# A hybrid diffusion layer on eight cores: token chunks asked for early on the sync engine's queue, with weight images, a moved bias load and padded queries

**Profiler page.** One profiled execution on the slowest core, in us unless ns is written; L12 is line 12 of the kernel. 1 busy time (PEld: TensorE's weight loads), 2 busy tenths in 40 slices (PEclk: granted clock), 3 DMA queues, 4 the chain that ended last, 5 costly groups with the idle time before them and its releaser, 6 DMA issues.

```text
span 848.9 us, 14318 instructions; the slowest of 8 cores (832.7 to 848.9 us)
## 1 busy us (share of the span) xinstructions
PE 747.3 (88%) x4740; PEld 410.3 (48%) x4740; DVE 466.2 (55%) x700; ACT 366.5 (43%) x636; POOL 254.0 (30%) x256
## 2 busy tenths in 40 slices
PE   0368659998778999998798999999999999999997
PEld 0224325454424444445466546666555555544443
DVE  3044635338744566455344578988888888411111
ACT  4044534687446444441433365655566655300000
POOL 2032500061100211103543542744444444323332
PEclk9998789999879999999999999999999999999999
DMA  9987690397795888507974980964434342413111
GB/s 188 156 151 215 155 202 17 51 101 99 100 160 102 121 126 133 83 1 128 221 100 68 206 114 12 119 83 54 53 51 57 53 63 33 73 51 88 63 75 62
DMA packets 92954, 84.66 MB, mean 100 GB/s; under 512 B 7378, under 2 KB 84050, under 8 KB 92884
## 3 DMA queue, kind: packets, MB, share of 16 engines
q0 software_dynamic: 77792, 61.94, 50.4%
q1 hardware_dynamic: 15092, 21.81, 9.0%
HBM read 128.89 MB, written 10.49 MB: 164 GB/s over the span
## 4 chain that ended last, share of the span: by engine, by line
PE 69%; DMA 17%; issue 4%; ACT 4%; DVE 4%; POOL 2%; POOLq 0%; DVEq 0%; ACTq 0%; SPq 0%
PE ps L822 17%; PE ps L839 13%; PE ps L826 9%; PE ps L733 7%; DMA sb_ring<-w_in 4%; PE ps L746 3%; DMA sb_xres_p<-xp 3%; DMA sb_xin<-xs 3%; DMA sb_EB<-eb 2%; DMA sb_ring<-w_mod 2%; PE ps L712 2%; PE ps L697 2%; PE ps L759 2%; DMA sb_ring<-w_np 2%; PE ps L622 2%
## 5 line engine op out<-in xcount | busy, mean ns | idle before, releaser
L1031 DVE SCALAR_TENSOR_TENSOR sb_tab<-ps,sb_cvec,sb_tab 128x510 f32<-128x510 f32 (+1 forms) x264 | 196.4, 749 | 30.7 <-ACT sb_tab L1015 11.1
L822 PE MATMUL ps<-sb_hT_p,sb_ring 128*128 128x512 bf16 x704 | 155.9, 379 | 0.8 <-DVE sb_tab L1031 0.8
L1015 ACT ACTIVATE sb_tab<-ps,sb_cvec 128x512 f32<-128x512 f32 x132 | 102.3, 778 | 94.6 <-PE ps L822 61.6
L487 POOL TENSOR_TENSOR sb_actT<-sb_tab 128x512 bf16<-128x512 f32 x66 | 84.0, 1273 | 135.8 <-ACT sb_tab L996 135.8
L839 PE MATMUL ps<-sb_ring,sb_actT 128*128 128x512 bf16 x528 | 114.1, 379 | 0.0
L822 PEld LDWEIGHTS ps<-sb_hT_p,sb_ring 128*128 128x128 bf16 x704 | 68.6, 98 | 79.4 <-issue 1.3
L826 PE MATMUL ps<-sb_hT_s,sb_ring 128*128 128x258 bf16 x704 | 81.0, 273 | 1.0 <-DVE sb_tab L1031 1.0
L839 PEld LDWEIGHTS ps<-sb_ring,sb_actT 128*128 128x128 bf16 x528 | 51.7, 98 | 62.1
L826 PEld LDWEIGHTS ps<-sb_hT_s,sb_ring 128*128 128x128 bf16 x704 | 68.3, 97 | 14.7 <-issue 1.3
L939 ACT ACTIVATE sb_PT<-ps 128x514 bf16<-128x514 f32 (+1 forms) x72 | 44.3, 616 | 63.0 <-PE ps L697 62.2
L1023 DVE TENSOR_TENSOR sb_ybuf<-ps,sb_GF 128x512 f32<-128x512 f32 x24 | 16.6, 692 | 95.6 <-PE ps L839 95.6
(11 more groups left out here) (173 smaller groups left out, 1070.4 us busy)
## 6 DMA issues: line engine op xcount, KB each, us to landing
sb_ring<-w_mod POOLq DMA_DIRECT2D x12, 1024.0 KB, 20.5
sb_ring<-w_up POOLq DMA_DIRECT2D x22, 512.0 KB, 9.1
sb_ring<-w_in POOLq DMA_DIRECT2D x18, 512.0 KB, 12.7
sb_xin<-xs SPq DMA_DIRECT2D x9, 512.0 KB, 8.9
sb_xin<-xp SPq DMA_DIRECT2D x8, 512.0 KB, 7.7
sb_xres_p<-xp POOLq DMA_DIRECT2D x8, 512.0 KB, 14.7
sb_ring<-w_down POOLq DMA_DIRECT2D x4, 1024.0 KB, 9.5
yp<-sb_ybuf SPq DMA_DIRECT2D x16, 256.0 KB, 2.0
```

The source lines that it names most:

```text
L487: e.tensor_tensor(out=dst, in0=tab[:, s, 0, :], in1=tab[:, s, 1, :], op=ALU.mult).then_inc(*inc("act.T", k))
L822: i = e.matmul(ps[:, b, :], lhsT=r[:, kc, o0:o0 + 128], rhs=hT_p[:, kc, t * 512:(t + 1) * 512], start=kc == 0, stop=kc == 7)
L1015: e.activation(out=dst, in_=src, func=AF.Identity, scale=cvc[:, ch, 1:2], bias=cvc[:, ch, 3:4]).then_inc(*inc("cv.%s0" % nm, k))
L1031: return e.scalar_tensor_tensor(out=out, in0=a, scalar=s, in1=b, op0=op0, op1=op1)
```

**Old kernel.**

| | before |
|---|---|
| three timed runs, us | 848.52, 849.35, 852.5 |
| median, us | 849.35 |
| profiled execution, span of the slowest core, us | 848.9 |
| spans of the eight cores, us | 832.7 to 848.9 |
| PE busy | 747.3 us (88%) |
| DVE, ACT, POOL busy | 466.2, 366.5, 254.0 us |
| chain that ended last | PE 69%, DMA 17%, issue 4%, ACT 4%, DVE 4%, POOL 2% |

**Reference program.**

```python
def _layer(x, cond, attend, ...):
    sa, ca, ga, sf, cf, gf = _modulation(cond, w_mod, b_mod)     # silu(cond) @ w_mod + b_mod, six parts
    h = _modulated_norm(x, norm_mix_g, sa, ca)                   # rms norm, scale, shift
    p, q, k, v, gp, gn = _mixer_inputs(h, w_in, q_norm_g, k_norm_g)
    na = attend(q, k, v)            # context: dense; latent: 8x16 window with a bias table + 512 cached keys
    pool = _pool_mixer(p, pool_w, pool_scale)                    # window means 2/4/8/16
    x = x + ga * _merge(pool, na, gp, gn, w_pool_proj, w_na_proj, w_o)
    h = _modulated_norm(x, norm_ffn_g, sf, cf)
    x = x + gf * _conv_ffn(h, w_up, ffn_conv_w, ffn_conv_b, w_down)
    return x, k, v
```

**Change tried.**

- Every large weight is laid out on the host as images of 128 x 4096, one for each ring load, so that a partition's part of a load is one stretch of memory; loads that were two (gate, up and branch projections) become one. The bias table is laid out in the same way.
- SyncE asks for token chunks 0 to 3 at once, for 4 to 14 behind the third modulation unit (11 to 14 also behind the norms that free their buffer) and for 15 and 16 behind the fourth, into places of their own: the future latent activations, the future latent keys, the four old buffers, and ring place 3.
- GpSimd asks for the query and pooling weights directly behind the value weights.
- A step `NR` takes the inverse roots of several chunks together, and a step `X` the scaling; the order of the front is new.
- The first bias load waits for an earlier product and is asked for ahead of two gate loads.
- Latent queries are kept twice, each with the other head's 64 partitions set to zero, and their score matmuls run over 128 partitions.
- In the last group of the down projection the four tiles are finished one after the other, and VectorE makes their final additions.

```diff
-    out = [("N", c) for c in range(4)] + [("T", (0, i)) for i in range(4)] + [("MOD", 3)]
...
+    out = N(0, 1, 2, 3) + R(0, 3) + X(0, 1, 2, 3) + T(0, 0, 1, 2, 3) + [("MOD", 3)]
+    out += K(0) + K(1) + KR(0) + K(2) + KR(1) + N(4) + K(3) + KR(2) + N(5) + V(0) + KR(3) + R(4, 5) + N(6) + X(4, 5) + V(1) + N(7) + V(2) + K3(0) + R(6, 7)
...
+    xin_b, xin_c, xin_r = sb("xin_b", [128, 4, D], F32, H0 + 16384), sb("xin_c", [128, 3, D], F32, Z), sb("xin_r", [128, 2, D], F32, R0_ + 24576)
...
-        mod_unit = lambda u, place: unit(("mod", u), place, [(whole, wm[:, :, u * 512:(u + 1) * 512])], ("mod.mm", u))
+        image = lambda key, place, src, freed_by, n=8: unit(key, place, [(lambda r: flat(r[:, 0:n, :]), src[:, 0:512 * n])], freed_by)
+        mod_unit = lambda u, place: image(("mod", u), place, w_mod[u], ("mod.mm", u))
...
+        in_unit("v", 0, 3, ("V.mm", 16))
+        ring.take("ring3", ("x",), (("n.xh", 16),))
+        in_unit("q", 1, 1, ("Q.mm", (3, 3)))
+        in_unit("p", 2, 0, ("PS.mm", 3))
...
-                e.wait_ge(*(at("S.mm", (3, 3)) if t == 0 else at("PV.mm", (3, 3))))
+                e.wait_ge(*(at("S.mm", (2, 3)) if t == 0 else at("PV.mm", (3, 3))))
...
         pn_unit("p", 0, 0)
         mod_unit(9, 3)
+        eb_load(0, 0)
         g_unit("p", 0, 0, 1)
+        row_unit(0, 0, 4)
         g_unit("p", 0, 1, 3)
-        eb_load(0, 0)
-        row_unit(0, 0, 4)
+        eb_load(0, 1)
         row_unit(0, 1, 2)
-        eb_load(0, 1)
...
-                        i = e.matmul(ps[:, b + o, p0:p0 + n], lhsT=KT_s[64 * o:64 * o + 64, j, kc0:kc0 + 128],
-                                     rhs=Q_s[64 * o:64 * o + 64, j, t * 257 + q0:t * 257 + q0 + n], start=ctx, stop=True, skip_group_check=True)
+                        i = e.matmul(ps[:, b + o, p0:p0 + n], lhsT=KT_s[:, j, kc0:kc0 + 128],
+                                     rhs=qs(o, j)[:, t * 257 + q0:t * 257 + q0 + n], start=ctx, stop=True, skip_group_check=True)
...
-                for u in range(3):
-                    r = ready(("dn", j, u))
-                    for oi in range(4):
+                last = (j, gr) == (1, 2)
+                for a in range(4 if last else 3):
+                    for c in range(3 if last else 4):
+                        u, oi = (c, a) if last else (a, c)
+                        r = ready(("dn", j, u))
...
+                    if (j, gr) == (1, 2):
+                        e.wait_ge(*at("dn.gf", k))
+                        tt(yb, yb, xres_s[:, oi, 512:1024], ALU.add).then_inc(*inc("dn.yv", k))
...
-        for c in range(4):
+        for c in range(15):
+            if c == 4:
+                e.wait_ge(*at("mod.mm", 2))
             x_load(c)
-        e.wait_ge(*at("k1"))
-        x_load(4)
-        x_load(5)
-        e.wait_ge(*at("ring0", ("v",)))
-        x_load(6)
-        x_load(7)
-
+        e.wait_ge(*at("mod.mm", 3))
+        x_load(15)
+        x_load(16)
```

More of the change, by code:

```diff
@@ L68, in _kv_plan @@
 def _kv_plan():
-    out = [("N", c) for c in range(4)] + [("T", (0, i)) for i in range(4)] + [("MOD", 3)]
[L72 to L78, removed]
+    N, X, T = (lambda *cs: [("N", c) for c in cs]), (lambda *cs: [("X", c) for c in cs]), (lambda g, *i: [("T", (g, k)) for k in i])
+    K, KR, K3, V = (lambda c: [("K", c)]), (lambda c: [("KR", c)]), (lambda c: [("K3", c)]), (lambda c: [("V", c)])
+    R = lambda a, b: [("NR", (a, b))]
+    out = N(0, 1, 2, 3) + R(0, 3) + X(0, 1, 2, 3) + T(0, 0, 1, 2, 3) + [("MOD", 3)]
+    out += K(0) + K(1) + KR(0) + K(2) + KR(1) + N(4) + K(3) + KR(2) + N(5) + V(0) + KR(3) + R(4, 5) + N(6) + X(4, 5) + V(1) + N(7) + V(2) + K3(0) + R(6, 7)
+    out += X(6, 7) + V(3) + K3(1) + T(1, 0, 1) + K3(2) + T(1, 2, 3)
+    out += K(4) + K(5) + K3(3) + KR(4) + K(6) + KR(5) + N(8) + K(7) + KR(6) + N(9) + V(4) + KR(7) + N(10) + R(8, 10) + X(8, 9, 10) + V(5) + K3(4) + N(11) + V(6) + K3(5)
+    out += T(2, 0, 1) + N(12) + V(7) + K3(6) + T(2, 2) + N(13) + K3(7) + T(2, 3) + R(11, 13) + X(11, 12, 13)
     for g in (2, 3, 4):
@@ L81, in _kv_plan @@
         s = 3 * (g - 2)
[L82 to L85, removed]
+        more = [N(14), N(15), N(16), R(14, 16) + X(14, 15, 16)] if g == 2 else [[]] * 4
+        out += [("KS", (g, 0))] + more[0] + [("KS", (g, 1))] + [("R1", (g, 0)), nxt[0], ("VS", s), nxt[1]] + more[1] + [
+                ("KS", (g, 2)), ("R1", (g, 1)), nxt[2], ("VS", s + 1), nxt[3]] + more[2] + [
+                ("KS", (g, 3)), ("R1", (g, 2)), ("VS", s + 2), ("R1", (g, 3))] + more[3]
     return [s for s in out if s]
@@ L216, in _write_program @@
     ck, cv = din("ck", [8, 512, 64]), din("cv", [8, 512, 64])
-    w_mod, w_in, pool_w = din("w_mod", [D, 6 * D]), din("w_in", [D, 4096]), din("pool_w", [4, 128, 128])
-    w_pp, w_np, w_o = din("w_pp", [512, D]), din("w_np", [512, D]), din("w_o", [D, D])
-    w_up, w_down = din("w_up", [D, 2 * DFF]), din("w_down", [DFF, D])
+    w_mod, w_in, pool_w = din("w_mod", [12, 128, 4096]), din("w_in", [8, 128, 4096]), din("pool_w", [4, 128, 128])
+    w_pn, w_o = din("w_pn", [2, 128, 4096]), din("w_o", [2, 128, 4096])
+    w_up, w_down = din("w_up", [11, 128, 4096]), din("w_down", [6, 128, 4096])
     cvec_d, bgagf_d = din("cvec", [128, NCV]), din("bgagf", [1, 2048])
-    ident_d, blk_d, eb_d = din("ident", [128, 128]), din("blk", [128, 128]), din("eb", [4, 2, 128, 2, EBW])
+    ident_d, blk_d, eb_d = din("ident", [128, 128]), din("blk", [128, 128]), din("eb", [4, 2, 128, 2 * EBW])
     pmask_d = din("pmask", [128, 530])
@@ L237, in _write_program @@
     st_n = sb("st_n", [128, 16], F32, C0 + 3168)
+    st_x = sb("st_x", [128, 17], F32, C0 + 5600)
     st_k = sb("st_k", [128, 2, 8], F32, C0 + 3232)
@@ L255, in _write_program @@
     Q_s = sb("Q_s", [128, 4, 514], BF16, Z + 33280)
+    Q1_s = sb("Q1_s", [128, 4, 1152], BF16, H0 + 16384 + 1824)
     naT_p = sb("naT_p", [128, 4, 1024], BF16, Z + 37408)
@@ L273, in _write_program @@
     raw = sb("raw", [128, 2, 257], F32, W + 57472)
-    EB = sb("EB", [128, 2, 2, EBW], BF16, W)
+    EB = sb("EB", [128, 2, 2 * EBW], BF16, W)
     th = sb("th", [128, 4, 512], F32, W + 11328)
@@ L294, in _write_program @@
     bank, slot = banks.place, ring.place
[L296 to L302, removed]
     psc = cvec[:, 64:68]
@@ L320, in _write_program @@
     qtile = lambda t: (hT_p[:, :, t * 512:(t + 1) * 512], 512) if t < 2 else (hT_s[:, :, 383 + (t - 2) * 257:640 + (t - 2) * 257], 257)
-    qdst = lambda j, t: Q_p[:, j % 2, t * 512:(t + 1) * 512] if t < 2 else Q_s[:, j, (t - 2) * 257:(t - 1) * 257]
+    qs = lambda o, j: (Q_s, Q1_s)[o][:, j, 0:514]
     pch = {"p": (4, 256, 272, pT_p, pooled_p), "s": (1, 514, 530, pT_s, pooled_s)}
@@ L331, in _write_program @@
     h2_by = lambda i: ("hT.act", "hT.dve")[i % 2]
+    xat = lambda c: xin[:, c % 4, :] if c < 4 else xin_b[:, c - 4, :] if c < 8 else xin_c[:, c - 8, :] if c < 11 else xin[:, c - 11, :] if c < 15 else xin_r[:, c - 15, :]
+    xsem = lambda c: "x%d" % (c if c < 11 else c - 11 if c < 15 else c - 4)
     KT_by = lambda c: ("K.KT.act", "K.KT.dve")[c % 2]
@@ L348, in unit @@
                 e.dma_start(out=dst(R[s]), in_=src).then_inc(*dma("ring%d" % s, key))
-        whole = lambda r: r[:, :, :]
-        lo, hi = (lambda r: r[:, :, 0:256]), (lambda r: r[:, :, 256:512])
-        mod_unit = lambda u, place: unit(("mod", u), place, [(whole, wm[:, :, u * 512:(u + 1) * 512])], ("mod.mm", u))
-        in_unit = lambda k, place, c0, freed_by: unit((k,), place, [(whole, win[:, :, c0:c0 + 512])], freed_by)
-        row_unit = lambda which, uu, place: unit(("row", which, uu), place, [(whole, wm[:, :, (6 * which + 4 + uu) * 512:(6 * which + 5 + uu) * 512])], ("row.mm", (which, uu)))
-        o_unit = lambda uu, place: unit(("o", uu), place, [(whole, wo[:, :, uu * 512:(uu + 1) * 512])], ("O1.mm", (11, uu)))
+        flat = lambda r: r.rearrange("p k c -> p (k c)")
+        image = lambda key, place, src, freed_by, n=8: unit(key, place, [(lambda r: flat(r[:, 0:n, :]), src[:, 0:512 * n])], freed_by)
+        mod_unit = lambda u, place: image(("mod", u), place, w_mod[u], ("mod.mm", u))
+        in_unit = lambda k, place, n, freed_by: image((k,), place, w_in[n], freed_by)
+        row_unit = lambda which, uu, place: image(("row", which, uu), place, w_mod[6 * which + 4 + uu], ("row.mm", (which, uu)))
+        o_unit = lambda uu, place: image(("o", uu), place, w_o[uu], ("O1.mm", (11, uu)))
         def pn_unit(tag, j, place):
-            unit(("pn", tag, j), place, [(lambda r: r[:, 0:4, :], wpp[:, :, j * 512:(j + 1) * 512]), (lambda r: r[:, 4:8, :], wnp[:, :, j * 512:(j + 1) * 512])],
-                 ("M.C", (4 * j + 3, 1) if tag == "p" else (4 * j + 3,)))
+            image(("pn", tag, j), place, w_pn[j], ("M.C", (4 * j + 3, 1) if tag == "p" else (4 * j + 3,)))
         def g_unit(tag, j, q, place):
-            o = j * 512 + q * 256
-            unit(("g", tag, j, q), place, [(lo, win[:, :, 2048 + o:2304 + o]), (hi, win[:, :, 3072 + o:3328 + o])],
```

(123 more changed lines are left out.)

2 lines of the change are left out of this document (1 added, 1 removed).

**Estimate beforehand.** The prediction took the front to be bound by arrivals. It summed 849 - 14 (front) - 7 (bias load) - 3 (tail) = 825 us, said 824 for a slightly higher clock, and gave a range of 807 to 838 us.

**Effect.**

| | before | after |
|---|---|---|
| median, us | 850.12 | 842.46 |
| timed executions, us | 848.52 to 852.5 | 843.64, 841.97, 842.95, 832.17 |
| profiled execution: own time, span of the slowest core, us | span 848.9 | 843.64, 842.1 |
| PE busy, us | 747.3 | 757.5 |
| chain: PE, DMA, DVE | 69%, 17%, 4% | 77%, 7%, 5% |

A forecast was written before the change was run, and what follows sets the result against it.

The forecast's parts named there:

- the front: Norm, keys and values, 65 to 127 us: earlier chunk requests remove a 23.02 us wait; 28 us at most, 14 credited.
- the bias load: First bias load, 225 to 248 us: asked for earlier and ahead of two gate units, about 7 us gained.
- the tail: End of kernel: four GpSimd additions go to VectorE, last group finishes tile by tile; about 3 us gained.
- Weight images: Weight loads, judged from w_up and w_down: bytes and not row lengths seem to set the time; credited nothing.
- padded queries: Latent score matmuls: padding keeps the column count, so zero was taken.
- shorter idle might raise the clock a little: Whole kernel: shorter idle may raise the granted clock a little further, moving the forecast from 825 to 824 us.
- The strongest way to the other side: Front: chunks and early weights delay last modulation unit and key weights up to 20 us; 852 us; chance of slower 0.04.

**Why the prediction was wrong.**

The forecast was 824 us, between 807 and 838; measured were 842.46 us against 850.12, a ratio of 0.9893 (0.9855 to 0.993). The direction was right. The main cause of the 18 us that were missing is a granted clock of 0.81 on two of the eight cores in three of four executions: it cost 9 to 10 us, since the kernel took 832.17 us in the execution without it and 833.32 us, by the median, when run again. The other 9 us are the kernel's own: by medians over the cores the front gave 11 of the 14 us credited, the bias load 2 of 7 and the tail 0.5 of 3. Weight images and padded queries, both put at zero, were not nothing: the images keep the early chunks from holding up the weights (21 us), and the padding's loss and gain of some 7 us each happen to cancel.

**The clock on one pair of cores, not foreseen.** The forecast said that shorter idle might raise the clock a little. Idle did get shorter, but on the undisturbed cores the mean clock of the whole execution stayed where it had been (0.971 to 0.981, before 0.969 to 0.981). In three of the four executions two neighbouring cores had a mean clock of 0.943 to 0.948. In the profiled one they ran at a granted clock of 0.81 from about 80 to 240 us, with falls to 0.5 at idle: a level between the two usual ones, 0.5 (1.2 GHz) and 1.00 (2.4 GHz). These two ended at 842.1 and 841.0 us and the other six at 826.0 to 828.7. Before the fall TensorE had been busy for 4.00 of 4 us on a disturbed and an undisturbed core alike, and all eight ran the feed-forward part, which is denser, at 1.00. The same kernel run again, six times, took 831.95 to 834.04 us, with no core's mean clock under 0.969 (ratio 0.9808, 0.9781 to 0.9835). That the low clock belongs to the program is not shown. In an execution of a version with late chunks and row weights all eight cores held 0.81 for long stretches, four of them through the feed-forward part, so the level is not bound to early chunks, images or the front; and one execution of the kernel before took 973.24 us with mean clocks of 0.807 to 0.824 on four cores. What brought it to one pair in those three executions stays open. The Trainium skill, "TensorE: Matmul & The Clock Gate", Part 1, tells of a current limiter that takes a whole die to 13/16 of the clock. The level of 0.81 agrees; that only two of a die's four cores had it does not, and here the measurement decides.

**Padding, credited zero.** The forecast said that the padded queries keep the column count, and so took zero. The sum of zero came out nearly right by luck: a loss and a gain cancel, and both were missed. Clearing the padded halves took two VectorE operations of 1.77 us in the path of the first latent query, and the query stage grew from 80 to 88 us. With the clearing moved to GpSimd and all else kept that stage took 82 us and the kernel 826.44 us (ratio 0.9755, against 0.9808 for the changed kernel run again). In turn latent attention, 139.5 us without padding, takes 133.4 us with it, because a pair of products over 64 partitions between two full ones took 423 ns, where two padded products take 330. With the padding taken out alone the kernel took 833.08 us, the same as with it. Counting columns saw neither the added VectorE work in a stage of short chains nor the cost of changing from full to half products.

**The images, credited nothing: the error of mechanism with the largest price.** The forecast took from w_up (1 MB in 9.1 us) and w_down (9.5 us) that bytes set the time, whatever the row length. That holds where one queue works by itself: from 505 to 730 us, where most of these loads are, the trace of the kernel before has no packet from SyncE's queue, and after the change they land in 10.7 and 9.8 us, no faster. In the front two queues work at once and move equal numbers of packets, so the queue with the larger packets moves more bytes. The trace of the kernel before shows the equal counts already, in the stretch of its 23.02 us wait for a chunk, from 100 to 125 us on core 7 (packets, MB, share):

```profile
q0 software_dynamic: 2571, 2.60, 75.3%
q1 hardware_dynamic: 2591, 2.21, 36.1%
```

With the weights in rows again and all else kept the kernel took 854.77 us, 0.9% slower than before, because the chunks took 4.09 of 5.2 MB from 45 to 65 us and the context values began 21 us late. With images the weights take 2.67 of 4.1 MB.

**The front, credited 14 us for the early chunks.** On the undisturbed cores the first query came 11.1 us earlier by the median, and 16.0 us earlier on core 7, whose rows the forecast had read (137.5 against 153.5 us); the size was near. But early requests alone make about half of the 11: with the chunks at their old moments and images kept it came at 142.3 instead of 136.6 us, and the kernel took 837.04 us. With the chunks at their old moments and the weights in rows it came at 142.4 to 144.8 us on cores at the usual clock, against 147.7 before. So some 4 us come with the new order and the rest of the change, which no run takes apart.

**The strongest way to the other side.** It was that the chunks would delay the weights by up to 20 us and the kernel would end at 852 us. Its mechanism is real: with early chunks and the weights in rows the context values came 21 us later and the kernel took 854.77 us. The forecast gave it to the change as a whole and the images nothing, and so did not see that they are what prevents it.

**The bias load, credited 7 us.** Right in kind, too large. On the slowest core before, TensorE waited 4.7 us for it; from the first latent score to the first bias product the cores took 9.8 us (median) before and take 8.1 now. The gain is 5.0 us on the slowest core, 4.6 and 7.0 on two others, and under 2 us on the other five. The 23 us stretch that the forecast read it from also held the end of the query stage.

**The tail, credited 3 us.** About 0.5: from the start of the last matmul to the end it took 5.3 us before and 4.8 after. The forecast took four additions to stand behind the last matmul. On the slowest core they began at 841.07, 842.37, 843.66 and 844.96 us, the first two ahead of the last matmul's start at 843.57. After the change two additions of 0.7 us still follow it, and then the last store and the end of the program.

Had every core kept its clock, 833 us would have been inside the stated range, 9 us above the forecast. But it would have been so by errors that cancel: nothing for images and padding, too much for early chunks, bias load and tail.

**What to carry to other kernels.**

When a transfer is moved beside another, look at the packets of both queues in that stretch: here they moved equal numbers of packets, so the larger packet got the larger share, and the layout of the transfer that must come first was worth more (21 us at the context values) than the moment of the request (some 5 us at the first query). A row read where one queue works by itself says nothing on two.

Count an operation's cost in the stage where it lands, not by its columns: two clearings of 1.77 us on a busy engine took back 6 of the 11 us that the front had gained, and on GpSimd they cost nothing here. And before a gain is believed lost, look at the span and clock of every core: two cores of eight set the time here.

**What was not expected of the hardware.**

- Weights and chunks moved 393 and 394 packets, or 1127 and 1126, in the same 20 us, whatever their size.
- A pair of products over 64 partitions each runs together (3 ns apart), but between full products it takes 423 ns, where two products over 128 partitions take 330.
- A granted clock of 0.81 held on two neighbouring cores from about 80 to 240 us, with a fall to 0.5 at idle in between and a return to 0.81, while the other two cores of that die stayed at their usual levels; six later executions of the same program all ended within 834.04 us, and the profiled one of them did not show it. In an execution of another version two cores of each die held it from 50 to over 510 us, and the other two from 542 or 569 us on.
